# Transposing normed rows and the per-layer input by DMA in a hybrid decoder layer on eight cores

## The edit

SyncE issues a DMA transpose from the normed block in SBUF (`xnE`, `xnF`) or from `pb` to the tile that the products read. TensorE's transposes, ACT's copies to `actT` and DVE's copies to `h3T` and `pT` are gone. SyncE's loads of the residual rows move into the event list, so that the transposes stand between them. In `SEQ_L` the `f1` event comes in the same step as the norm, one step earlier than before. The `xnE` and `xnF` buffers are released by the transposes' completion.

```diff
-            out[c] = [("e", t - 1)] * (t >= 1) + [("d", t)]
+            out[c] = [("e_dt", t - 1)] * (t >= 1) + [("d", t)]
...
+ROWS = {7: [("own_in", 0)] + [("x_row", t) for t in range(4)], 9: [("x_row", 4)], 11: [("x_row", 5)], 13: [("x_row", 6)],
+        15: [("x_row", 7), ("oT_in", 2)], 23: [("oT_in", 3), ("x_row", 8), ("x_row", 9), ("x_row", 10), ("x_row", 11)],
+        28: [("x_row", 12), ("x_row", 13)], 31: [("x_row", 14), ("x_row", 15)]}
...
-        for what, sk in (("dn", 0), ("s", 0), ("f2", 2), ("f1", 1)):
+        for what, sk in (("dn", 0), ("s", 0), ("f1", 0), ("f2", 2)):
...
# TensorE
         if fg == 0 and j == 0:
-            pe.wait_ge(k.n_hT, N_D + 4 * tg + 4)
+            for t in (4 * tg + 2, 4 * tg + 3):
+                pe.wait_ge(*e_turned(k, t))
...
-        if what == "e":
-            pe.wait_ge(k.n_xn, N_D + i + 1)
...
-            transposes(k.ptb[i % 2], k.xnE[i % 2][:], 8).then_inc(k.n_tr, 1)
...
-        if what == "f1":
-            pe.wait_ge(k.n_xn, N_F + t + 1)
...
-            transposes(k.ptb[0], k.xnF[t % 4][:], 8).then_inc(k.n_tr, 1)
...
-            transposes(k.ptb[1], k.pb[t % 4][:], 2).then_inc(k.f_trp, 1)
         if what == "f2":
-            pe.wait_ge(k.f_h3, t + 1)
-            pe.wait_ge(k.f_pT, t + 1)
+            pe.wait_ge(*rows_turned(k, t))
+            pe.wait_ge(*p_turned(k, t))
...
# ACT
-        if what == "e":
-            act.wait_ge(k.n_tr, N_D + i + 1)
-            act.copy(out=k.actT4[:, i // 4, :, i % 4 * 128:(i % 4 + 1) * 128], in_=k.ptb[i % 2].rearrange("p (c t) -> p c t", c=8)).then_inc(k.n_hT, 1)
...
# DVE
             if i >= 2:
-                dve.wait_ge(k.n_tr, n - 1)
+                dve.wait_ge(*e_turned(k, i - 2))
             scale_row(k.xnE[i % 2][:], k.x_t[i], n, k.gmlp_b).then_inc(k.n_xn, 1)
...
             if t >= 4:
-                dve.wait_ge(k.n_tr, n - 3)
+                dve.wait_ge(*rows_turned(k, t - 4))
             scale_row(k.xnF[t % 4][:], k.x_t[t], n, k.gple_b).then_inc(k.n_xn, 1)
-        if what == "f1":
...
-            dve.tensor_copy(out=k.h3T[t % 4][:], in_=k.ptb[0].rearrange("p (c t) -> p c t", c=8)).then_inc(k.f_h3, 1)
...
-            dve.tensor_copy(out=k.pT[t % 4][:], in_=k.ptb[1][:, 0:256]).then_inc(k.f_pT, 1)
...
# SyncE
-    load_oT(1)
-    for t in range(8):
-        load_x(t)
...
+        if what == "oT_in":
+            load_oT(i)
+        if what == "x_row":
+            load_x(i)
+        if what == "e_dt":
+            sp.wait_ge(k.n_xn, N_D + i + 1)
+            sp.dma_start_transpose(out=k.actT4[:, i // 4, :, i % 4 * 128:(i % 4 + 1) * 128], in_=k.xnE[i % 2][:]).then_inc(k.e_dT[i % 2], 16)
...
-    for t in range(NT):
-        sp.wait_ge(k.f_ot, 2 * t + 2)
-        sp.dma_start(out=k.y[t * 128:(t + 1) * 128, :], in_=k.ot[t % 2][:]).then_inc(k.f_out[t % 2], 16)
+    for what, t in SEQ_L:
+        if what == "f1":
+            sp.wait_ge(k.f_pb[t % 4], 16 * (t // 4 + 1))
+            if t >= 4:
+                sp.wait_ge(k.f_zp, 2 * (t - 3))
+            sp.dma_start_transpose(out=hv(k.pT[t % 4][:], 2, 128), in_=k.pb[t % 4][:]).then_inc(k.f_pT[t % 4], 16)
+            sp.wait_ge(k.n_xn, N_F + t + 1)
+            if t >= 4:
+                sp.wait_ge(k.f_zg, 2 * (t - 3))
+            sp.dma_start_transpose(out=k.h3T[t % 4][:], in_=k.xnF[t % 4][:]).then_inc(k.f_h3[t % 4], 16)
+        if what == "f2":
+            sp.wait_ge(k.f_ot, 2 * t + 2)
+            sp.dma_start(out=k.y[t * 128:(t + 1) * 128, :], in_=k.ot[t % 2][:]).then_inc(k.f_out[t % 2], 16)
```

More of the change, by code:

```diff
@@ L220, in gate_tails @@
         if c % 2 == 1:
-            out[c] = [("e", t - 1)] * (t >= 1) + [("d", t)]
+            out[c] = [("e_dt", t - 1)] * (t >= 1) + [("d", t)]
     out[24] = [("ns", 7)]
-    out[25] = [("e", 7), ("d", 8)]
+    out[25] = [("e_dt", 7), ("d", 8)]
     out[26] = [("ns", 8), ("d", 9)]
[L225 to L228, removed]
+    out[27] = [("e_dt", 8), ("ns", 9), ("d", 10)]
+    out[28] = [("e_dt", 9), ("ns", 10), ("d", 11)]
+    out[29] = [("e_dt", 10), ("ns", 11)]
+    out[30] = [("e_dt", 11)]
     return out
 TAILS = gate_tails()
+ROWS = {7: [("own_in", 0)] + [("x_row", t) for t in range(4)], 9: [("x_row", 4)], 11: [("x_row", 5)], 13: [("x_row", 6)],
+        15: [("x_row", 7), ("oT_in", 2)], 23: [("oT_in", 3), ("x_row", 8), ("x_row", 9), ("x_row", 10), ("x_row", 11)],
+        28: [("x_row", 12), ("x_row", 13)], 31: [("x_row", 14), ("x_row", 15)]}
 def seq_gates(at):
@@ L261, in seq_gates @@
         for what, i in TAILS.get(c, ()):
[L262 to L265, removed]
+            add(what, i, {"d": 3.5, "e_dt": 0.0, "ns": 0.0}[what])
+        for what, i in ROWS.get(c, ()):
+            add(what, i, 0.0)
+    for what, i in (("d", 12), ("d", 13), ("ns", 12), ("d", 14), ("ns", 13), ("e_dt", 12), ("d", 15), ("ns", 14),
+                    ("e_dt", 13), ("u", 0), ("ns", 15), ("e_dt", 14), ("u", 1), ("u", 2), ("e_dt", 15)):
+        add(what, i, {"d": 3.5, "e_dt": 0.0, "u": 1.8, "ns": 0.0}[what])
     return ev
@@ L272, in pt_users @@
 def pt_users():
-    uses = [w for w in SEQ if w[0] in ("rb_tr", "qk_tr", "tr", "ob_tr") or w[0] == "x_tr" or (w[0] == "e" and w[1] % 2 == 0)]
+    uses = [w for w in SEQ if w[0] in ("rb_tr", "qk_tr", "tr", "ob_tr") or w[0] == "x_tr"]
     return dict(zip(uses[1:], uses[:-1]))
@@ L647, in sems @@
         self.d_z = s("d_z")
+        self.e_dT = [s("e_dT%d" % i) for i in range(2)]
         self.d_new = s("d_new")
@@ L659, in sems @@
         self.f_pb = [s("f_pb%d" % i) for i in range(4)]
-        self.f_trp = s("f_trp")
-        self.f_h3 = s("f_h3")
-        self.f_pT = s("f_pT")
+        self.f_h3 = [s("f_h3%d" % i) for i in range(4)]
+        self.f_pT = [s("f_pT%d" % i) for i in range(4)]
         self.f_zg = s("f_zg")
@@ L683, in pt_copied, with e_turned, rows_turned, p_turned @@
         return k.r_aT, i - NT + 1
-    if what == "e":
-        return k.n_hT, N_D + i + 1
     return k.b_cp, ATT.copy_no[use]
+def e_turned(k, i):
+    return k.e_dT[i % 2], 16 * (i // 2 + 1)
+def rows_turned(k, t):
+    return k.f_h3[t % 4], 16 * (t // 4 + 1)
+def p_turned(k, t):
+    return k.f_pT[t % 4], 16 * (t // 4 + 1)
 def step_of(q):
@@ L1051, in pe_program @@
             down(NF - 1, t)
-        if what == "f1":
-            pe.wait_ge(k.n_xn, N_F + t + 1)
-            if t >= 1:
-                pe.wait_ge(k.f_h3, t)
-            transposes(k.ptb[0], k.xnF[t % 4][:], 8).then_inc(k.n_tr, 1)
-            pe.wait_ge(k.f_pb[t % 4], 16 * (t // 4 + 1))
-            if t >= 1:
-                pe.wait_ge(k.f_pT, t)
-            transposes(k.ptb[1], k.pb[t % 4][:], 2).then_inc(k.f_trp, 1)
         if what == "f2":
-            pe.wait_ge(k.f_h3, t + 1)
-            pe.wait_ge(k.f_pT, t + 1)
+            pe.wait_ge(*rows_turned(k, t))
+            pe.wait_ge(*p_turned(k, t))
             if t == 0:
@@ L1483, in dve_program @@
             if t >= 4:
-                dve.wait_ge(k.n_tr, n - 3)
+                dve.wait_ge(*rows_turned(k, t - 4))
             scale_row(k.xnF[t % 4][:], k.x_t[t], n, k.gple_b).then_inc(k.n_xn, 1)
-        if what == "f1":
-            dve.wait_ge(k.n_tr, N_F + t + 1)
-            if t >= 4:
-                dve.wait_ge(k.f_zg, 2 * (t - 3))
-            dve.tensor_copy(out=k.h3T[t % 4][:], in_=k.ptb[0].rearrange("p (c t) -> p c t", c=8)).then_inc(k.f_h3, 1)
-            dve.wait_ge(k.f_trp, t + 1)
-            if t >= 4:
-                dve.wait_ge(k.f_zp, 2 * (t - 3))
-            dve.tensor_copy(out=k.pT[t % 4][:], in_=k.ptb[1][:, 0:256]).then_inc(k.f_pT, 1)
         if what == "f2":
@@ L1724, in pool_program @@
         if u == 8:
-            pool.wait_ge(k.n_tr, N_D + NT)
+            for t in (NT - 2, NT - 1):
+                pool.wait_ge(*e_turned(k, t))
             pool.wait_ge(k.d_z, 2 * NT)
@@ L1746, in load_p @@
         if t >= 4:
-            pool.wait_ge(k.f_trp, t - 3)
+            pool.wait_ge(*p_turned(k, t - 4))
         load(k.pb[t % 4][:], k.p_own[t * 128:(t + 1) * 128, :], k.f_pb[t % 4])
@@ L1870, in sp_program @@
                 load_oT(0)
[L1871 to L1874, removed]
-    load_oT(1)
-    for t in range(8):
-        load_x(t)
[L1878 to L1883, removed]
+        if what == "own_in":
+            for j in range(2):
+                sp.wait_ge(k.m_out[j], 16 * 8)
+            sp.wait_ge(k.m_ob, NT)
+            sp.dma_start(out=k.gmlp_b[:], in_=bcast_rows(k.g_mlp, D)).then_inc(k.c_gmlp, 16)
+            load_oT(1)
+        if what == "oT_in":
[5 more added lines that the diff above has]
+            sp.dma_start_transpose(out=k.actT4[:, i // 4, :, i % 4 * 128:(i % 4 + 1) * 128], in_=k.xnE[i % 2][:]).then_inc(k.e_dT[i % 2], 16)
     sp.wait_ge(k.n_xn, N_D + NT)
     sp.dma_start(out=k.gple_b[:], in_=bcast_rows(k.g_ple, D)).then_inc(k.c_gple, 16)
-    for t in range(NT):
-        sp.wait_ge(k.f_ot, 2 * t + 2)
-        sp.dma_start(out=k.y[t * 128:(t + 1) * 128, :], in_=k.ot[t % 2][:]).then_inc(k.f_out[t % 2], 16)
```

(2 more changed lines are left out.)

## The computation

```python
x = x + (gate_r * ret_branch + gate_a * att_branch) @ w_o

u = rmsnorm(x, g_mlp) @ w_up                       # w_up: 1024 x 4096
x = x + jnp.square(jax.nn.relu(u)) @ w_down        # w_down: 4096 x 1024

gate_p = jax.nn.sigmoid(rmsnorm(x, g_ple) @ w_ple_gate)
return x + gate_p * (p_i @ w_ple_proj)             # p_i: 256 values a token
```

## Baseline

| what | before |
|---|---|
| median of 3 runs | 1595.6 us (1594.83 to 1596.01) |
| profiled execution, slowest core (core 0) | span 1595.8 us |
| spans of the 8 cores in it | 1577.2 to 1595.8 us |
| TensorE (PE) busy | 1492.0 us, 93% |
| DVE, ACT, POOL busy | 708.6, 675.3, 773.7 us |
| mean granted TensorE clock, core 0 | 0.986 |
| DMA queues q0 (POOL), q1 (SyncE), share of 16 engines | 20.1%, 14.7% |

### One profiled run, no edit

One profiled execution on the slowest core, in us unless ns is written; L12 is line 12 of the kernel. 1 busy time (PEld: TensorE's weight loads), 2 busy tenths in 40 slices (PEclk: granted clock), 3 DMA queues, 4 the chain that ended last, 5 costly groups with the idle time before them and its releaser, 6 DMA issues.

```text
span 1595.8 us, 29037 instructions; the slowest of 8 cores (1577.2 to 1595.8 us)
## 1 busy us (share of the span) xinstructions
PE 1492.0 (93%) x8448; PEld 770.8 (48%) x8448; DVE 708.6 (44%) x1204; ACT 675.3 (42%) x2160; POOL 773.7 (48%) x801
## 2 busy tenths in 40 slices
PE   4889999979999999999899999999999999999997
PEld 2445555546666555555444444444444444444443
DVE  2635666536565777777522332320310301303554
ACT  3835555556767666677522222333012022032222
POOL 3736666656666777866431211236035054064443
PEclk8999999989999999999999999999999999999999
DMA  6980111291111723557662102076331233001221
GB/s 166 219 182 24 38 51 51 51 152 52 45 52 45 159 74 100 112 109 156 118 109 92 41 0 67 27 145 106 53 54 19 35 54 53 1 14 24 68 69 79
DMA packets 94054, 122.26 MB, mean 77 GB/s; under 512 B 14032, under 2 KB 73296, under 8 KB 93904
## 3 DMA queue, kind: packets, MB, share of 16 engines
q0 software_dynamic: 45808, 48.93, 20.1%
q1 hardware_dynamic: 48096, 71.50, 14.7%
HBM read 150.19 MB, written 19.14 MB: 106 GB/s over the span
## 4 chain that ended last, share of the span: by engine, by line
PE 80%; DMA 5%; DVE 5%; issue 4%; ACT 3%; POOL 1%; DVEq 0%; SPq 0%; ACTq 0%; POOLq 0%
PE pz L726 47%; PE ps L726 22%; PE pt L731 4%; DMA sb_rtb<-rtabs 2%; PE po L726 2%; DMA sb_wb<-w_in 2%; DVE sb_tB L1375 1%; DVE sb_qkf L1401 1%; ACT sb_tB L1183 1%; PE ps L926 1%; DMA sb_oTg<-scr_o 1%; PE po L946 1%; POOL sb_kf L1577 1%; PE po L794 0%; ACT sb_oTt L1208 0%
## 5 line engine op out<-in xcount | busy, mean ns | idle before, releaser
L726 PE MATMUL pz<-sb_wb,sb_hT_own 128*128 128x512 bf16 x1664 | 392.9, 381 | 0.1
L1549 POOL TENSOR_TENSOR sb_aT<-sb_rl 128x512 bf16<-128x512 f32 x128 | 133.8, 1048 | 243.9 <-ACT sb_rl L1097 243.9
L726 PEld LDWEIGHTS pz<-sb_wb,sb_hT_own 128*128 128x128 bf16 x1664 | 176.5, 112 | 137.6 <-issue 2.8
L726 PE MATMUL ps<-sb_wdn,sb_aT 128*128 128x512 bf16 x1024 | 223.9, 379 | 0.0
L726 PE MATMUL pz<-sb_actT,sb_wu 128*128 128x512 bf16 x1024 | 222.0, 379 | 0.0
L1097 ACT ACTIVATE sb_rl<-pz 128x512 f32<-128x512 f32 x128 | 76.4, 597 | 308.5 <-PE pz L726 303.1
L1660 POOL TENSOR_TENSOR sb_tA<-sb_tA,sb_tB 128x512 f32<-128x512 f32 x85 | 127.4, 1499 | 99.7 <-DVE sb_tB L1375 97.0
L1470 DVE TENSOR_TENSOR sb_x_t<-ps,sb_x_t 128x512 f32<-128x512 f32 x64 | 44.1, 691 | 274.5 <-PE ps L726 274.4
L726 PEld LDWEIGHTS pz<-sb_actT,sb_wu 128*128 128x128 bf16 x1024 | 100.1, 98 | 120.1
L726 PEld LDWEIGHTS ps<-sb_wdn,sb_aT 128*128 128x128 bf16 x1024 | 99.6, 98 | 117.5
L726 PE MATMUL pz<-sb_wb,sb_hT_pre 128*128 128x512 bf16 x464 | 117.9, 400 | 30.3 <-DVE sb_rtB L1297 14.5
(11 more groups left out here) (209 smaller groups left out, 2349.5 us busy)
## 6 DMA issues: line engine op xcount, KB each, us to landing
sb_wb<-w_in POOLq DMA_DIRECT2D x15, 1024.0 KB, 20.9
sb_tab<-atabs SPq DMA_DIRECT2D x69, 128.0 KB, 2.7
scr_att<-sb_ut SPq DMA_DIRECT2D x32, 264.0 KB, 2.1
sb_xt<-x_pre SPq DMA_DIRECT2D x16, 512.0 KB, 8.7
sb_xt<-x_own SPq DMA_DIRECT2D x16, 512.0 KB, 3.9
sb_wu<-w_up POOLq DMA_DIRECT2D x8, 1024.0 KB, 11.2
sb_wdn<-w_down POOLq DMA_DIRECT2D x8, 1024.0 KB, 15.1
y<-sb_ot SPq DMA_DIRECT2D x16, 512.0 KB, 2.6
```

What stands on the lines that cost most here:

```text
L726: ins = pe.matmul(out, l, r, start=(i == 0), stop=(i == n - 1))
L1549: pool.tensor_tensor(out=k.aT[:, j, tg * 512:(tg + 1) * 512], in0=k.rl1[u % 2][:], in1=k.rl1[u % 2][:], op=ALU.mult).then_inc(k.e_aT, 1)
```

## Expected

TensorE was taken as the bound in both changed stretches. At most 27.4 us removed less 6.3 us added gave 21 us; with 1.5 us kept for small new waits, the forecast was 1576 us, range 1568 to 1600.

## On the chip

New time over old: 0.9847, so faster.

The changed kernel took 1573.0 us (median) against 1595.8 us: 22.8 us less. The ratio is 0.9847, interval 0.9832 to 0.9861, so it is 1.5% or about 24 us faster.

What follows compares the result with a forecast made beforehand.

Steps and rivals of the forecast that it cites:

- TensorE's time: Gates and last stage: transposes leave TensorE's queue, sixteen last-stage rows giving 9.0 us and sixteen MLP rows 7.2 us.
- Waits that go: Gates and last stage: TensorE's waits for copies behind the transposes (5.7 us) and for normed MLP rows (5.5 us) can go.
- How long a transpose takes: Both stretches: a 256 KB DMA transpose was estimated to land in 6 us with the reordering, from plain 512 KB transfers.
- the weight loads in the same stretch may slow a transpose without harm: MLP rows: slower landings cost nothing, since later rows' up-projections start tens of microseconds after they are normed; no charge.
- the forecast's sum of 21 us: Whole change: at most 27.4 us removed less 6.3 us added, before the allowance for new waits.
- exposed transposes: Last stage: landing time not hidden, 4.0 us at the first gate block and 2.3 us at the last.
- the 1.5 us kept for small waits: Whole change: allowance of 1.5 us held back from the gain for small new waits.

## Afterwards

### Why the prediction was right, with one step that was wrong

The forecast was 1576 us in a range of 1568 to 1600, and 1573.0 us was measured. The main cause is shown. TensorE is the bound in both stretches; the change took 288 transposes out of its program, and with them the waits that its in-order queue had for their inputs and their copies. The gates stage fell from 279.3 to 265.3 us and the last stage from 146.6 to 132.3 us on the slowest core. When identity transposes that waited for no data were put back in TensorE's program, 12 us of the gain of about 24 us were lost: by the mean of the cores 7.6 of 15.4 us in the last stage and 8.1 of 14.9 us in the gates, with 3.0 us less in the MLP. So about half of what the two stretches gained is TensorE's own time, and the other half the waits. With the last stage alone changed the kernel gained 14.9 us, with the MLP rows alone 10.3 us, and the whole change is about their sum.

The Trainium skill, "DMA: Bandwidth & Descriptors", section "Issuing engines are not separate DMA queues", says that transfers started by different engines run on the same 16 DMA engines and interleave. The trace agrees: a transpose from SyncE's queue took 21.7 us beside loads from POOL's queue, and at most 9.8 us on any core with the loads of the first down weights, half of those bytes, issued later.

Point by point:

- **TensorE's time.** The ten transposes of a last-stage row were charged at 0.56 us, the eight of an MLP row at 0.45 us, 16.2 us in all. This held. Put back without waits they cost 7.6 us in the last stage and 8.1 us in the gates, by the mean of the cores.
- **Waits that go.** The forecast credited TensorE's waits of 5.7 us for the copies out of PSUM and 5.5 us for normed rows. Both are gone from the list. The term was too small. A 1.4 us wait for a normed row of the last stage went too, and so did a dip of the clock behind one of the others. In the kernel before, eight transposes and eight matmuls of 512 columns right after such a wait took 1.01 and 3.07 us, where the same took 0.61 and 1.89 us later, 1.6 us more (first line from the list of TensorE's waits, the others from its timeline, core 0):

```profile
PE pt L731 <- DVE sb_xnF L1288: 1.4, 1, 1.4
...
987.56 1.01 PE L731 MATMUL po<-sb_ident,sb_xnE 128*128 128x128 bf16 x8 [2.55 <-DVE sb_xnE L1288]
988.37 3.07 PE L726 MATMUL pz<-sb_wo,sb_hT_own 128*128 128x512 bf16 x8
991.28 1.89 PE L726 MATMUL po<-sb_wo,sb_hT_own 128*128 128x512 bf16 x8
...
1008.54 0.61 PE L731 MATMUL pt<-sb_ident,sb_xnE 128*128 128x128 bf16 x8
```

- **How long a transpose takes.** It was estimated at 6 us from plain transfers of 2.6 and 5.2 us; the traces show 3.0 to 3.1 us. The estimate charged 6.3 us to the first and the last gate block of the last stage. Neither waited for a transpose on the slowest core; what showed in that stage is one wait of 2.0 us at the second step, for DVE, which scales the first row before it adds the next. Set against these 2.0 us, the term was too high by 4.3 us. The Trainium skill, "Advanced Engine Details and Errata", section "X-Bar Transpose (TRN2)", says that transposing transfers are as fast as regular ones. The trace agrees in the time to landing only: 3.1 us for a transpose of 256 KB, 3.0 us for a plain store of 512 KB. The transpose moved half the bytes in that time, and no run here compares the two at equal size.
- **The step that failed: "the weight loads in the same stretch may slow a transpose without harm."** They slowed it sevenfold (21.7 us against 3.1), and the MLP stretch grew by 7.2 us on the slowest core, which is 8.9 us above the 386.9 us that it takes without the collision: 4.6 us of wait for ACT, 2.0 us for the up weights and 2.2 us of lower clock. (TensorE waited for the up weights before POOL stood still: their load landed 21.9 us after its issue beside the transposes, against at most 13.8 us on the slowest core before. No run separates this part.) The prediction asked only when TensorE reads the transposed rows, and that slack was indeed tens of microseconds. It did not ask who else waits for the landing. DVE waits for it before it refills one of the two `xnE` buffers, and POOL before it issues the next weights, which stand in its program ahead of the squarings that feed the MLP. From POOL the delay went to ACT (its two relu buffers full), from ACT to TensorE (4.6 us), and then the granted clock fell to a mean of 0.66 over 10 us. Setting POOL's wait, with the weight loads behind it, eight squarings later left the transposes as late as before and brought the MLP from 389.1 to 395.8 us, by core, to 386.8 us on every core; five of the eight cores had had no wait for the up weights, so for them the whole gain comes with this edit. Issuing 2 MB of the weights later made the longest landing 9.8 us instead of 21.7 us, the MLP 386.9 or 387.0 us, and the ratio to the kernel before 0.9796 instead of 0.9847. That is 8 us which the change left behind.

The ledger of the slowest core: 16.2 us of TensorE's time, 12.6 us of waits (5.7, 5.5 and 1.4), and 3.3 us of lower clock behind two waits in the kernel before (the 1.6 us above, and 1.7 us behind a wait for POOL's `mT_a` that both kernels have, which is chance), less 2.0 us for DVE in the last stage and 8.9 us in the MLP, give 21.2 us; its three stretches gave 14.0 + 14.3 - 7.2 = 21.1 us. That the forecast's sum of 21 us came so near is luck, because errors offset each other: 4.3 us too much charged for exposed transposes and 4.7 us too little credited for waits and clock, against nothing charged for the collision with the weight loads, which the 1.5 us kept for small waits did not cover.

What stays open: why the four cores that reach the gates 5 to 11 us later than the others have the longer landings (20.6 to 21.7 us against 16.3 to 18.8 us). Their first up weights land later as well (after at most 19.7 to 21.9 us, against 13.6 to 15.1 us), so the transposes are not the only transfers that are slower there. Four cores come late in the kernel before too, though not the same four. It was not tried with equal starts.

### What to carry to other kernels

When work moves from the bounding engine to a DMA, price each of its former followers, not only the reader of the result: whoever reuses its source buffer, and whoever takes its completion as a signal for the next load, waits for the landing too, and an in-order engine that waits there stops feeding the others. Look at what fills the DMA engines in just that stretch, and at the longest landing rather than the median. A bulk load that is needed tens of microseconds later should be issued behind the small transfers that somebody waits for.

### What the runs showed of the hardware

- A DMA transpose of 128 x 1024 bf16 from SBUF to SBUF occupied SyncE's issue for 1.22 us and landed 3.1 us after issue; one of 128 x 256 took 2.9 us. The size hardly matters here. With 48 of them on the queue, the output stores' median time to landing went from 2.6 to 3.0 us.
- They move many small packets: q1 went from 48,096 to 86,496 packets, as many more as there are new packets under 512 bytes (38,400), for 9.4 MB more.
- Beside 4 MB of weight loads on POOL's queue the same transpose took 16.3 to 21.7 us, and its issue on SyncE was held up to 9.1 to 11.1 us, by core.
- The clock after one and the same wait differs. In the kernel before an idle time of 2.65 us of TensorE (for POOL's `mT_a`) was followed on core 0 by blocks of eight matmuls of 2.50 and 3.01 us, on core 5 of the same execution by two of 1.89 us. With the last stage alone changed, a wait of 2.0 us was followed by sixteen matmuls of 5.30 us on two cores and of 3.61 us on the six others. So one wait can cost over 1.5 us more on one core than on another, and a difference of this size between two cores says nothing of a change.
